# Row stores before the routing chain, first norms one tile ahead, and attention steps without bias products

**Profile.** How to read it: one execution, slowest core, us unless ns; L and a number is a source line. 1 busy time by engine, 2 the same in 40 slices (tenths; PEclk the granted TensorE clock), 3 DMA queues, 4 the chain that set the end, 5 groups by cost and what they waited for, 6 DMA issues and landing times.

```text
span 2534.4 us, 34160 instructions; the slowest of 8 cores (2450.0 to 2534.4 us)
## 1 busy us (share of the span) xinstructions
PE 1796.5 (71%) x11032; PEld 989.0 (39%) x11032; DVE 941.1 (37%) x1720; ACT 836.5 (33%) x1330; POOL 462.2 (18%) x522
## 2 busy tenths in 40 slices
PE   4799358329766666477777888787884269998587
PEld 1244122115333333233255666555622135554333
DVE  2566543332211111266533333333233223232265
ACT  2333413112111111156445555555421212222253
POOL 0000310422111111243200000000003121112354
PEclk8799678669887777678899999989987679999688
DMA  7153444148999999741276666696842059999862
GB/s 186 39 171 111 104 102 81 45 78 157 199 205 188 183 178 183 187 145 50 35 105 87 89 93 102 98 109 96 124 126 67 32 135 308 284 290 301 232 188 96
DMA packets 100593, 354.10 MB, mean 140 GB/s; under 512 B 13344, under 2 KB 25632, under 8 KB 81968
## 3 DMA queue, kind: packets, MB, share of 16 engines
q0 software_dynamic: 45472, 197.78, 45.5%
q1 hardware_dynamic: 52080, 150.79, 18.1%
q10 hardware_dynamic: 2848, 3.15, 0.5%
HBM read 393.61 MB, written 137.95 MB: 210 GB/s over the span
## 4 chain that ended last, share of the span: by engine, by line
PE 48%; DMA 23%; DVE 10%; issue 7%; ACT 6%; another core or an unknown queue 4%; POOL 1%; ACTq 0%; DVEq 0%; SPq 0%; POOLq 0%
PE ps L261 45%; DMA xt<-xnd,xi 12%; DMA ysd<-ysb 5%; PE ps L265 3%; DMA xt<-xnd,xs 2%; DMA gb<-ysd,slots 1%; ACT pt L278 1%; DMA gpd<-gc 1%; ACT sq L278 1%; DMA h<-xP 1%; DVE q L299 1%; DVE xgC L299 1%; DMA ring<-w 1%; DVE xnb L299 1%
## 5 line engine op out<-in xcount | busy, mean ns | idle before, releaser
L261 PE MATMUL ps<-xTT,ring 128*128 128x384 bf16 (+1 forms) x2304 | 367.6, 321 | 38.6 <-DVE ysb L305 22.9
L261 PEld LDWEIGHTS ps<-xTT,ring 128*128 128x128 bf16 x2304 | 218.2, 100 | 187.3 <-issue 58.1
L261 PE MATMUL ps<-xgA,w 128*128 128x512 bf16 x768 | 193.7, 408 | 86.4 <-DMA xgA<-gpd 69.0
L278 ACT ACTIVATE pt<-ps,cst_s 128x512 bf16<-128x512 f32 (+1 forms) x288 | 181.0, 658 | 83.2 <-PE ps L261 76.4
L261 PE MATMUL ps<-xgD,wh 128*128 128x512 bf16 x512 | 144.8, 434 | 85.7 <-DVE q L299 56.7
L265 PE MATMUL ps<-idb,xt 128*128 128x128 bf16 x800 | 72.2, 256 | 187.4 <-DMA xt<-xnd,xi 162.5
L261 PE MATMUL ps<-ring,hdn 128*128 128x512 bf16 x800 | 204.1, 416 | 0.3 <-DVE hdn L281 0.3
L261 PE MATMUL ps<-sq,ones_bf 128*128 128x512 bf16 x256 | 104.1, 443 | 113.5 <-ACT sq L278 110.2
L261 PE MATMUL ps<-xgC,ring 128*128 128x512 bf16 x512 | 144.0, 420 | 25.9 <-DVE h L281 14.3
L278 ACT ACTIVATE sq<-h 128x512 bf16<-128x512 f32 x192 | 111.0, 623 | 152.1 <-PE ps L261 124.7
L281 DVE TENSOR_TENSOR hdn<-ps,sgs 128x384 bf16<-128x384 f32 (+1 forms) x144 | 75.0, 527 | 229.8 <-PE ps L261 193.4
(11 more groups left out here) (209 smaller groups left out, 2631.1 us busy)
## 6 DMA issues: line engine op xcount, KB each, us to landing
ring<-w_moe POOLq DMA_DIRECT2D x48, 1024.0 KB
ysd<-ysb SPq DMA_DIRECT2D x96, 512.0 KB
w<-w_moe POOLq DMA_DIRECT2D x48, 1024.0 KB
ring<-w SPq DMA_DIRECT2D x48, 1024.0 KB
ysd<-zt SPq DMA_DIRECT2D x19, 512.0 KB
xnd<-xrow SPq DMA_DIRECT2D x32, 256.0 KB
yT<-h SPq DMA_DIRECT2D x32, 256.0 KB
h<-xP SPq DMA_DIRECT2D x14, 512.0 KB
```

The lines of the kernel that those rows point to most:

```text
L261: return self.op('pe', lambda e: e.matmul(out, lhsT=lhsT, rhs=rhs, start=start, stop=stop, **kw), ins=[lhsT, rhs], outs=[out], inc=inc)
L278: return self.op('act', lambda e: e.activation(out=out, in_=in_, func=func, **kw), ins=ins, outs=[out])
```

**Old kernel.**

| what | value |
|---|---|
| median of 3 runs | 2541.95 us (2538.1 to 2543.45) |
| profiled execution, its own time | 2535.46 us |
| its span | 2534.4 us |
| spans of the 8 cores | 2450.0 to 2534.4 us |
| busy: PE, DVE, ACT, POOL | 1796.5, 941.1, 836.5, 462.2 us |
| the chain that ended last | PE 48%, DMA 23%, DVE 10%, issue 7%, ACT 6% |
| routing stages (by the chain of waits) | about 426 to 575 us and 1894 to 2055 us |
| attention with its projections | about 1253 to 1805 us |

**Computes.**

```python
for i in range(2):
    xn = rms_norm(h, g_mix[i])
    h = h + (conformer_conv(xn, ...) if i == 0 else moba_attention(xn, ...))
    h = h + hier_moe(rms_norm(h, g_ffn[i]), ...)      # top-1 group of 4, top-2 of its 4 experts
    h = h + sigmoid(rms_norm(h, g_ple[i]) @ ple_w_gate[i]) * (p[i] @ ple_w_proj[i])

# attention: 8 heads of 128, 2048 tokens in 8 blocks of 256 keys; a query sees its own block
# and the 3 best past blocks (all past blocks, while there are at most 3)
s_own = q @ k_own * scale - slope[head] * (t - key)     # causal mask
s_sel = q @ k_sel * scale - slope[head] * (t - key)
out   = softmax([s_sel, s_own]) @ [v_sel, v_own]
# slope[head] = 2 ** -(head + 1)
```

**Modification.** In phase A the norm of tile t+1 is emitted before the products of tile t, and the layer norm's subtraction is divided differently between DVE and POOL. In phase B `rows(2)` goes before `back(0, 12)`; the scatters leave `back` and follow `load_w(2)`, and `wts(0, 12)` follows them. In attention heads 2 to 7 drop the part of the position bias that is constant for a query; in their steps without a mask the bias product is left out, and the exponential is done in two halves with a bias of their own. The projection generator has six more yields, and is advanced 25 times instead of 19. Twelve instead of 8 of the 32 DMA semaphores go to the hardware queues.

```diff
-        self.dma_pool = {'hw': list(range(0, 8)), 'sw': list(range(8, 32))}
+        self.dma_pool = {'hw': list(range(0, 12)), 'sw': list(range(12, 32))}
...
+NSTEEP = 2
-    rh0[32:40] = -slopes[:, None] * (np.arange(S_LEN) % 256)[None, :]
+    rh0[32:32 + NSTEEP] = -slopes[:NSTEEP, None] * (np.arange(S_LEN) % 256)[None, :]
...
+                def rms0(tt):
+                    rms_tile(tt, 'g_mix', 0, lambda k: xn(k, tt * TT, TT))
+
+                rms0(0)
                 for tt in range(NTT):
-                    rms_tile(tt, 'g_mix', 0, lambda k, t1=tt: xn(k, t1 * TT, TT))
+                    if tt + 1 < NTT:
+                        rms0(tt + 1)
                     for c in range(2):
                         pw1(c, tt)
...
-                    S.tt('dve' if g % 5 in (1, 3) else 'pool', t1[:, g % 3, :], v, mean[:], ALU.subtract)
+                    S.tt('dve' if g % 4 == 1 else 'pool', t1[:, g % 3, :], v, mean[:], ALU.subtract)
...
+                def scatter(t0, nt):
                     for i in range(t0, t0 + nt):
                         for k in range(2):
                             S.dma('pool', idxd, tokid[:, i:i + 1], out_idx=isl[:, i, k:k + 1],
...
                 xnorm(2)
+                rows(2)
                 back(0, 12)
-                wts(0, 12)
                 tile_fn(3)
                 prev.close()
                 ring.append(sb(f"ring_{l}_2", [128, 3 * NIN], BF16, pc))
                 load_w(2)
-                rows(2)
+                scatter(0, 12)
+                wts(0, 12)
                 front(3)
                 back(12, 4)
+                scatter(12, 4)
                 xnorm(3)
                 rows(3)
...
                         if n >= 2:
                             C(n - 2)
+                        if 2 <= n < 8:
+                            yield
                         if first and 1 <= n <= 8:
                             B(n - 1)
                         if n < 8:
                             A(n)
...
+                        flat = hh >= NSTEEP
+                        plain = flat and ssel == 8
                         for par in range(2):
...
-                            S.mm(o, kT_[:, b, kt * 128:(kt + 1) * 128], qT_[:, b, lo:lo + w], True, False)
+                            S.mm(o, kT_[:, b, kt * 128:(kt + 1) * 128], qT_[:, b, lo:lo + w], True, plain)
+                            if plain:
+                                continue
                             S.mm(o, esl[0:72, b, par, ssel, :], rh[0:72, b, lo:lo + w], False, True)
...
-                        S.act(pb.rearrange("p a b -> p (a b)")[:, 0:tot], ps[:, 0:tot], AF.Exp,
-                              bias=cst[:, CO['ab'] + hh * 17 + dlt:CO['ab'] + hh * 17 + dlt + 1])
+                        pf_ = pb.rearrange("p a b -> p (a b)")
+                        for lo, hi in ((0, 256), (256, tot)) if plain else ((0, tot),):
+                            ai = CO['ab'] + hh * 17 + dlt + flat - (lo > 0)
+                            S.op('act', lambda e, lo=lo, hi=hi, ai=ai: e.activation(out=pf_[:, lo:hi], in_=ps[:, lo:hi], func=AF.Exp, bias=cst[:, ai:ai + 1]),
+                                 ins=[ps[:, 0:tot], cst[:, ai:ai + 1]], outs=[pf_[:, lo:hi]])
...
-                    attention(hh, side, 19)
+                    attention(hh, side, 25)
```

**Estimate beforehand.** The prediction took the kernel to be bound by waits rather than work at three places: routing, attention and first norms. Gains of 50 + 40 + 5 + 15 = 110 us gave 2432 us, range 2385 to 2490 us.

**Effect.** Run time went down by 4.0%.

The kernel takes 2440.8 us (2435.92 to 2444.4, 3 runs) where it took 2541.95 us (2538.1 to 2543.45): a ratio of 0.9603, 95% interval 0.9572 to 0.9635. The profiled execution ran for 2435.92 us. Executions in which one die ran slower at a lower clock are left out here and in all experiments, also of the kernel before, so three experiments rest on two runs each.

The account below looks back on a forecast made before the run.

Parts of the forecast that it names:

- Routing: Both layers' routing: copies of row tile 2 wait for row stores behind the third expert's weight load; 50 of 58.5 us go.
- Attention, the yields: Attention's projection: the new yields and 25 ticks remove half of its matmuls' 80.7 us wait for DVE, 40 us.
- Attention, the bias products: Attention steps without a mask: dropping bias products saves PE 22 us, less ACT's cost for half exponentials; 5 us gained.
- I leave 5 us: Attention's bias products: what is kept of PE's 22 us, as each such step takes 0.26 us more on ACT.
- First norms: Between 60 and 110 us PE is busy for 34.22 of 50 us; three tiles can hide their norms, 15 us.
- The other side: Routing and attention: the second `back` waits for the whole third weight load, ACT steps lengthen; 2560 us, chance of slower 0.04.

**Why the prediction was right in its time, and wrong in three of its terms.**

The forecast was 2432 us, by 110 us from four terms: 50 us for routing, 40 and 5 us for two parts of attention, and 15 us for the first norms. Measured were 2440.8 us, 101 us less than before. That the sum came so close is in part luck: a term that was too small made up for terms that were too large.

The main cause of the outcome is that waits went in three places. Between the slowest core before and the slowest core after, the two routing stages got 44 us shorter (446.4 and 240.1 us before, 434.6 and 207.5 us after), the stretch before the convolution 30 us (128.4 to 98.0 us), and attention 25 us (584.3 to 559.8 us). Each part was also put into the kernel before by itself, on chips where that kernel took 2511 and 2522 us. With the first norms one tile ahead alone, the convolution starts 28 us earlier (at 99 instead of 127 us) and the kernel takes 29 us less (its middle run); with the additional yields and ticks alone, the wait of the projection's matmuls falls from 84.4 to 34.2 us, attention from about 585 to 551 us, and the kernel takes 28 to 36 us less; the reordering of the routing alone took 2486.9 instead of 2510.7 us, 24 us less; leaving out the bias products alone won nothing. These add up to about 85 us. The joined change was measured against 2542 us. The other 16 us lie in the routing, which got 44 us shorter there, where the reordering alone was worth 24 us; why the kernel before waited longer in it on one chip than on another is open. The new split of the layer norm and the DMA semaphores were not tried by themselves, but the time from the first store of the layer norm to the first output product of the convolution was 61.5 us before and 62.3 us after.

*Routing: right place, and the mechanism right on one die only (50 us).* The prediction took the standing copies of row tile 2 for "waits for the row stores to land, because the third expert's weight load has been put into the DMA engines just ahead of them". It had read them on the slowest core, and there this step failed. In layer 0 of that core the load was issued at 497.08 us, when the wait of 16.33 us was over, and the DMA engines were idle in most of it. What the runs show instead: on the four cores of the die that ends later (the die behind), while POOL issues its 24 scatters (one every 1.24 us, 30 us in all), PE's results become known to the other engines late, once 30 us after the transposes' shown end, or PE itself issues one product in some 2.6 us, and whatever needs PE in that stretch stands still. With the rows moved alone, the wait of layer 0 went over to the next tile's statistics (23.58 and 7.83 us). With all scatters behind the second `back`, the statistics ran freely on all cores, and 37.02 us of waiting came with the scatters. So the runs tie the wait to the stretch in which POOL issues scatters; by what path one holds up the other, and whether the recording has a part in it, they do not show.

On the die that leads, where PE was not held up, the predicted mechanism did stand, in layer 1: there the load was issued 2.9 us ahead of the store, the store took 8.82 us to land, and ACT waited 7 to 13 us for it on the four cores. With the rows moved alone that wait shrank to 0.88 us on core 1, and the stage fell from 199.2 to 188.1 us. This die does not set the time. In its layer 0 the scatters simply start later, and 9 us were lost.

The reordering is worth what it takes out of these stretches: on the die behind the joined change won 16 us in layer 0 and 22 us in layer 1. Of the two moves it is that of the rows that counts in these runs: alone it made the kernel 24 to 33 us faster, the whole reordering about 24 us. So the 50 us were near what the slowest core won in the joined kernel (44 us), and twice what the reordering won alone.

The Trainium skill (Perfetto Trace Analysis, "Tensor Engine Instruction (MATMUL, LD_WEIGHTS)") says that a matmul's end in the profile is estimated, and that its semaphore is pushed only when PSUM has acknowledged. The traces here agree so far that a shown end and the release of its waiter are up to 30 us apart on the cores that are held up; whether PE finished late or told of it late can't be told from them.

*Attention, the yields: right mechanism, right size (40 us).* The prediction counted half of the projection's 80.7 us of waiting. With the yields and ticks alone attention got 32 to 38 us shorter. Of the 50 us that left the projection's wait, 14.5 us came back as a wait of the output's transposes for DVE.

*Attention, the bias products: wrong sign (5 us gained).* Leaving them out alone gave a ratio of 1.000, with attention 5 to 8 us longer; putting them back in the joined kernel made attention 5 to 6 us shorter. The step "I leave 5 us" set PE's saving against ACT's price, as if both were on the path. PE had waits to spare, and the removed work turned into wait: the projection's wait rose by 10 us, while ACT's extra half exponentials (471 ns each, two in place of one of 682 ns) lie between a step's scores and its products. That these are what made attention longer is argued, not shown: PE's granted clock fell too, from 0.92 to 0.91, and the projection's matmuls grew from 427 to 448 ns, which is 9 us over its 512 matmuls. So the joined change won 27 us in attention, where the yields alone had won 32 to 38.

*First norms: right mechanism, half the size (15 us).* The prediction counted PE's idle time alone, 15.5 us of which did go. As much again came from the clock: PE's busy time for the same matmuls fell from 66.3 to 51.3 us, as the granted clock rose from 0.72 to 0.89 with the shorter gaps. The Trainium skill (TensorE: Matmul & The Clock Gate, "Part 1: The HAM clock gate") says that the clock has two levels, 1.2 GHz for an idle engine and 2.4 GHz for a busy one; the traces of the two cores agree, for their granted clock takes only the values 0.5 and 1, and the 0.72 and 0.89 are means over both.

*The other side (2560 us, by a second `back` that waits behind the scatters and longer ACT steps)* shows in layer 0 of the leading die, as 9 us lost, and in the bias products.

**What to carry to other kernels.**

A wait that the profile puts down to an unknown queue has no cause yet. Look at the DMA view and at every engine's timeline in that stretch before pricing a move, and on a core of each die: here the same tile waited for its store on one die, and for PE on the other. Where idle PE runs at a low granted clock, count the busy time too: closing gaps paid twice in this kernel. And removing work from an engine that waits for another bought nothing here, where the price was put on the engine that it waits for.

**What the runs showed of the hardware.**

While POOL issued a long row of indirect DMAs, one die of the chip fell behind: PE then issued small matmuls one in 2.9 us, ACT got rows 30 us after their transposes had ended by the profile, and SP, which may have waited for PE between them, needed 13.83 us for three issues that took 1.41 us on the other die. It struck all four cores of a die and none of the other: die 1 in seven of the eight profiled executions read here, die 0 in the one of the kernel after. On those cores about 3.5% of PE's semaphore updates are also missing from the trace (10510 of 10904 on core 5 before), and some 16% of the records of DMA landings (9845 on core 5 against 11829 on core 0, before), on the others hardly any. So recording and delay go together here, and which of them brings the other is open. What decides which die it is, and whether it happens in an execution that is not recorded, was not tried.

A store of 256 KB that was issued 2.9 us behind 3 MB of weight loads took 8.82 us to land, with the DMA engines mostly 90% busy or more (layer 1, core 1, kernel before); where they were idle, such a store was over in about 2 us (layer 0, core 5).
